# Two output products of a two-layer mixer issued earlier, between the attention heads

### Which function is being tuned?

```python
def hybrid_mixer(h, w_in, ..., w_out):
    proj = h @ w_in
    ...
    o_dn = gated_deltanet(dn_q, dn_k, dn_v, dn_z, dn_a, dn_b, ...)   # chunks of 64, triangular solve, state
    o_fx = forgetting_attention(fx_q, fx_k, fx_v, fx_f, ...)
    o_pl = pool_mixer(pl_x, pool_w, pool_scale)
    return jnp.concatenate([o_dn, o_fx, o_pl], axis=-1) @ w_out
```

### Which lines change?

The products of pool tile 6 are issued after the last head's transposes, ahead of the first chunk, and those of tile 7 ahead of the state; the first output weight tile is split into its high part two heads earlier on ScalarE, and its low part is asked for one head earlier on VectorE.

```diff
@@ TensorE
                         if s + EARLY == LEVELS:
+                            pe.wait_ge(*after("scores_read", AH + XH + NH * (l + 1) - 2))
+                            pe.wait_ge(*after("pt_copied", AH + XH + NH * (l + 1) - 2))
+                            pe.wait_ge(*after("pool_split", l))
+                            out_slots.append(weights("wout2"))
+                            out_rows(0, out_slots[0][1], (6,), (0, 1), first=True)
                             first_chunk()
                         if s + EARLY == LEVELS + 1:
+                            out_rows(0, out_slots[0][1], (7,), (0, 1))
                             first_state()
...
+                    out_slots = []
+                    attention(AH + XH + NH * l, NH, scores2, pair_outs("fx_o", (l,), FV, True), True, between_heads,
+                              True, 1, after_scores=after_scores)
                     pe.wait_ge(*after("scores_read", AH + XH + NH * (l + 1) - 1))
                     pe.wait_ge(*after("pt_copied", AH + XH + NH * (l + 1) - 1))
-                    pe.wait_ge(*after("pool_split", l))
-                    j0, w0 = weights("wout2")
-                    out_rows(0, w0, (6,), (0, 1), first=True)
+                    j0, w0 = out_slots[0]
                     pe.wait_ge(*after("read", "state", l))
...
-                    out_rows(0, w0, (7,), (0, 1))
                     pe.wait_ge(*after("bv1", l))
@@ ScalarE
-                        if s + EARLY == LEVELS:
-                            high(2)
+                        if s + EARLY in (LEVELS - 2, LEVELS):
+                            high(1)
@@ VectorE
-                        if s + EARLY == LEVELS:
-                            low(2)
+                        if s + EARLY in (LEVELS - 1, LEVELS):
+                            low(1)
```

More of the change, by code:

```diff
@@ L1259, in between_heads @@
                         if s + EARLY == LEVELS:
+                            pe.wait_ge(*after("scores_read", AH + XH + NH * (l + 1) - 2))
[3 more added lines that the diff above has]
+                            out_rows(0, out_slots[0][1], (6,), (0, 1), first=True)
                             first_chunk()
                         if s + EARLY == LEVELS + 1:
+                            out_rows(0, out_slots[0][1], (7,), (0, 1))
                             first_state()
-                    attention(AH + XH + NH * l, NH, scores2, pair_outs("fx_o", (l,), FV, True), True, between_heads,
-                              True, 1, after_scores=after_scores)
                     out_bank = {(c, t): banks[2 * t + c] for c in range(2) for t in range(TT)}
```

### What did one profiled run look like?

One profiled execution on the slowest core, in us unless ns is written; L12 is line 12 of the kernel. 1 busy time (PEld: TensorE's weight loads), 2 busy tenths in 40 slices (PEclk: granted clock), 3 DMA queues, 4 the chain that ended last, 5 costly groups with the idle time before them and its releaser, 6 DMA issues.

```text
span 1345.3 us, 21330 instructions
## 1 busy us (share of the span) xinstructions
PE 1312.1 (98%) x7794; PEld 1125.2 (84%) x7794; DVE 1072.7 (80%) x1631; ACT 839.0 (62%) x1237; POOL 102.8 (8%) x102
## 2 busy tenths in 40 slices
PE   8999999999999999999999999899999999999999
PEld 7896798888889987888888998787888888888887
DVE  6999766765758876666666797758999999999998
ACT  5557654443446775454444568535888888888886
POOL 0000000000002140000000012201011010010111
PEclk9999999999999998999999999999999999999999
DMA  9642434565654521255555553039999999999997
GB/s 322 220 157 94 154 128 126 188 189 192 194 196 132 168 76 65 94 188 188 188 188 188 158 166 103 7 131 313 403 362 398 384 378 401 381 377 403 381 375 283
DMA packets 149558, 304.07 MB, mean 226 GB/s; under 512 B 7249, under 2 KB 79341, under 8 KB 149357
## 3 DMA queue, kind: packets, MB, share of 16 engines
q1 hardware_dynamic: 146736, 294.53, 62.0%
q0 software_dynamic: 2192, 7.87, 2.4%
q10 hardware_dynamic: 556, 0.67, 0.2%
HBM read 295.70 MB, written 7.34 MB: 225 GB/s over the span
## 4 chain that ended last, share of the span: by engine, by line
PE 86%; DVE 10%; ACT 3%; issue 1%; DMA 0%; SPq 0%; POOL 0%; DVEq 0%; ACTq 0%
PE bank L569 20%; PE bank L571 19%; PE bank L570 19%; PE bank L627 10%; PE bank L631 5%; DVE weights_split L2296 3%; DVE arena L2515 2%; PE bank L1212 1%; DVE features_split L2376 1%; PE bank L757 1%; PE bank L1479 1%; PE bank L724 1%; PE bank L1140 1%; PE bank L1098 1%; PE bank L1171 1%
## 5 line engine op out<-in xcount | busy, mean ns | idle before, releaser
L1692 ACT ACTIVATE weights_split<-weights 128x1024 fp32r<-128x1024 f32 (+4 forms) x266 | 258.4, 1022 | 235.1 <-PE bank L571 151.1
L2296 DVE TENSOR_TENSOR weights_split<-weights,weights_split 128x1024 fp32r<-128x1024 f32 (+4 forms) x258 | 294.8, 1184 | 127.6 <-ACT weights_split L1692 127.4
L569 PE MATMUL bank<-weights_split,features_split 128*128 128x512 f32 (+3 forms) x560 | 216.6, 387 | 1.0 <-DVE features_split L2314 0.8
L571 PE MATMUL bank<-weights_split,features_split 128*128 128x512 f32 (+3 forms) x560 | 212.6, 380 | 0.0
L570 PE MATMUL bank<-weights_split,features_split 128*128 128x512 f32 (+3 forms) x560 | 212.5, 379 | 0.0
L569 PE MATMUL bank<-weights_split,hidden_split 128*128 128x512 f32 x376 | 147.4, 392 | 0.0
L570 PE MATMUL bank<-weights_split,hidden_split 128*128 128x512 f32 x376 | 146.5, 390 | 0.0
L571 PE MATMUL bank<-weights_split,hidden_split 128*128 128x512 f32 x376 | 146.4, 389 | 0.0
L627 PE MATMUL bank<-features_split,weights_split 128*128 128x512 f32 x560 | 140.1, 392 | 0.3 <-DVE weights_split L2296 0.3
L3190 DVE TENSOR_TENSOR weights_split<-weights,weights_split 128x1024 fp32r<-128x1024 f32 x96 | 113.7, 1220 | 13.3 <-ACT weights_split L2118 11.2
L569 PEld LDWEIGHTS bank<-weights_split,features_split 128*128 128x128 f32 x560 | 105.8, 189 | 18.6 <-DVE features_split L2314 1.2
(11 more groups left out here) (442 smaller groups left out, 2472.7 us busy)
## 6 DMA issues: line engine op xcount, KB each, us to landing
weights<-in_moe_gate_dram SPq DMA_DIRECT2D x34, 1024.0 KB, 9.3
weights<-in_moe_down_dram SPq DMA_DIRECT2D x24, 1024.0 KB, 11.2
weights<-in_w_in_dram SPq DMA_DIRECT2D x20, 1024.0 KB, 5.3
weights<-in_w_up_dram SPq DMA_DIRECT2D x16, 1024.0 KB, 5.4
weights<-in_w_down_dram SPq DMA_DIRECT2D x16, 1024.0 KB, 5.0
moe_weights_in_normed<-in_moe_up_dram SPq DMA_DIRECT2D x16, 1024.0 KB, 10.2
moe_weights<-in_moe_up_dram SPq DMA_DIRECT2D x16, 1024.0 KB, 9.4
moe_weights_in_residual<-in_moe_gate_dram SPq DMA_DIRECT2D x16, 1024.0 KB, 8.9
```

The costliest lines, as they stand in the source:

```text
L569: pe.matmul(ps, lhs(0), rhs(0), start=start, stop=False, skip_group_check=shared)
L571: return pe.matmul(ps, lhs(1), rhs(0), start=False, stop=stop, skip_group_check=shared)
L1692: do(act.activation(split_flat(j)[:, 0, part], raw_flat(j)[:, part], ACT.Copy), "hi", j, b)
L2296: do(dve.tensor_tensor(split_flat(j)[:, 1, part], raw_flat(j)[:, part], split_flat(j)[:, 0, part].bitcast(F32), ALU.subtract), "lo", j)
```

### How long did it take before?

| what | value |
| --- | --- |
| median of three runs (lowest to highest) | 1347.32 us (1344.5 to 1347.6) |
| the profiled execution | 1347.19 us, span 1345.3 us |
| TensorE busy | 1312.1 us, 98% of the span |
| VectorE, ScalarE busy | 1072.7 us, 839.0 us |
| chain that ended last | TensorE 86%, VectorE 10%, ScalarE 3% |
| eight output products of heads 2 and 3 (from 523.00 us) | 0.88 us |
| ScalarE's wait before it copies the last level's product (523.12 us) | 2.33 us |

### What did the forecast say?

Most of the chain of waits was taken to lie on TensorE. Layer 0's steps summed to 543.2 against 542.94 us before, +0.3 us, with up to +0.5 in layer 1; forecast 1348.3 us, range 1344.5 to 1352.0.

### Did it help?

Run time went up by 0.78%.

The changed kernel took 1354.51 us (median of five runs, 1352.89 to 1357.94) against 1347.32 us. The recorded ratio is 1.0078, 95% interval 1.0058 to 1.0098; the quotient of the two medians is smaller, 1.0053, and the record does not say where the difference comes from. The kernel is slower by less than 1%, and lies outside the range. The execution profiled after took 1352.89 us, 5.7 us more than the one profiled before. It is the fastest of the five, with a mean granted clock of 0.988; the slowest, 1357.94 us, had 0.985.

The account below looks back on a forecast made before the run.

Parts of the forecast that it names:

- +0.3 and +0.5 us in the two layers: Changed stage: layer 0's sum ends at 543.2 against 542.94 us before, +0.3 us; layer 1 gives up to +0.5.
- The early split on ScalarE is free: ScalarE: the first output weights' high half moves to about 519.3 to 521.3 us, free given 2.33 us idle shortly afterwards.
- TensorE's wait ahead of the last head's transposes is not filled: TensorE: the 2.41 us wait stands before the last transposes, tile 6 follows them, so it is not filled.
- The two new waits: TensorE: about 1.75 us before tile 6 for the low halves, 1.4 us for VectorE's value difference; 3.1 us together.
- The full clock comes back early, behind tile 6 and the first chunk: TensorE: 5.3 us of unbroken work brings the full clock at 535.2 us, some 3.5 us earlier than before.
- are about paid back by the earlier clock: Changed stage: two new waits, 3.1 us, roughly offset by the full clock's return some 3.5 us earlier.
- The rival: TensorE: the 1.75 us wait holds the clock low through the first outputs, up to 3.4 us a layer, 1354 us; slower 0.19.

### Why was the prediction wrong?

The prediction was 1348.3 us, no change that counts; the change measured 1354.51 us, a ratio of 1.0078. (Its terms, +0.3 and +0.5 us in the two layers, add up to 1348.1 us; nothing hangs on the 0.2.)

**The main cause** is two waits of TensorE that the new order opens in each layer: 1.48 us for the low halves of the output weights ahead of tile 6, and 1.31 us for VectorE's value difference ahead of the second chunk's values, 2.8 us a layer and 5.6 us in all. In the two profiled executions the stage grew by 6.0 us over both layers and the span by 5.8 us. That the waits are the cause is shown by taking them away. With tile 6 behind the first chunk, which covers the first wait, the ratio to the kernel before fell from 1.0078 to 1.0036. With tile 7 alone put back behind the state products, which covers the second, it was 1.0055. With both covered while both tiles stay early (tile 6 behind the first chunk, tile 4 moved in front of the second wait, tile 5 into tile 4's old place) it was 1.0011, interval 0.9995 to 1.0028: the loss is gone. The waits' length does not account for all of it: the medians differ by 7.2 us, and the ratio of 1.0078 stands for some 10 us. The five runs of the change had a mean granted clock of 0.985 to 0.988, the runs of the kernel before (beside the experiments) 0.989 to 1.000, so a lower clock has a share; what it was in the stage is not known for runs without a trace.

**The early split on ScalarE is free: held.** It ran from 518.87 us. An inversion step ahead of it and the last head's transposes behind it both start 0.31 us sooner than in the trace before (517.52 against 517.83, 527.30 against 527.61), so nothing was lost between them.

**TensorE's wait ahead of the last head's transposes is not filled, as tile 6 stands behind them: held.** It is 2.41 us in both traces.

**The two new waits: held in size.** Forecast were 1.75 and 1.4 us; 1.48 and 1.31 us were measured.

**The full clock comes back early, behind tile 6 and the first chunk: held as far as it went.** Forecast at 535.2 us, it came at 534.19 us, where it came at 538.88 us before.

**That the two new waits "are about paid back by the earlier clock" is the step that failed.** The sum ended at the start of the second chunk's values, where it was nearly right: from the last transposes to there it is 15.79 us after (543.09 - 527.30) and 15.33 us before, +0.46 us against a forecast of +0.3. It took for granted that the clock then stays up. But it had fallen again at 541.02 us, while TensorE was still at the state products, so that the second chunk's twelve products took 2.82 us instead of 1.30, and tile 4 took 2.38 us (545.92 to 548.30) instead of 1.45 (544.24 to 545.69): 2.45 us a layer given back. In all TensorE worked 10.86 us at the lower level against 10.24 us before, so the clock returned nothing and the waits stood in full: 1.48 + 1.31 + half of 0.62 is 3.1 us, beside 2.9 us measured in layer 0 and 3.1 us in layer 1.

**The rival named 1354 us, and for another reason.** It had the wait ahead of tile 6 hold the clock low right through the first outputs; here the clock had risen by then and fell later, so that its number came near is luck. That course is possible, though: with tile 7 between the first outputs and the state products the clock stayed low for 27 us in layer 0 of the profiled execution, and that kernel's median was 1359.49 us.

Two explanations of the second fall were tried and neither held alone. It came without any wait when tile 7 stood behind the state products and no 512-column product ahead of them, and it came with the second wait when such products stood ahead. With them on both sides it stayed away in both layers, but the first low stretch was longer (13.65 us against 10.24 before) and the ratio was 1.0047 with the first wait left, so the second fall by itself was not the price. With tile 7 put back alone there were two stretches in each layer, 10.24 and 3.41 us, together the same 13.65 us, and the ratio was 1.0055, which cannot be told from 1.0047.

What stays open is what brought the second fall, and how much of the loss over all runs is the clock's: the profiled run of the change was the fastest of its five, 1.6 us below their median. That the order with both waits covered is any faster than the kernel before is not shown either.

### What carries over to other kernels?

Moving two pieces of work forward filled no wait here, as the only one near (2.41 us) stands ahead of their new places, and it opened two. So before moving, list what each piece needs (here a weight half that was ready 2.3 us after the operand of the step ahead) and which later wait it used to cover. Both lists are in the trace of the kernel before. A gain from an earlier clock should not be set against a wait unless the sum follows the clock to the point where both orders meet again.

### What did the runs show of the hardware?

The granted clock fell although TensorE was not waiting. With tile 7 put back alone behind the state products it fell at 542.1 us, and the profile, in which the ends of products are modelled, has TensorE busy for all of 538.8 to 545.5 us; what had run since the rise at 538.7 us was the end of the first outputs, the 24 state products (2.43 us, 64 x 64) and the start of one 512-column product. The Trainium skill ("TensorE: Matmul & The Clock Gate", section "HAM oscillation — how this bites in real kernels") describes the fall as what idle gaps of TensorE bring. In every trace here the clock fell within 1.4 us of the end of the wait ahead of the last transposes (2.40 or 2.41 us), which agrees in kind, though that section speaks of longer gaps. The fall without a gap does not agree, and there the measurement decides.

The rise is not a matter of the order alone. In one execution of the kernel with tile 7 between the first outputs and the state products the same instructions left the lower level after 10.2 us in layer 1 (879.6 to 889.9 us) and after 27.3 us in layer 0 (528.1 to 555.4 us), where the state products took 4.53 us instead of the 2.44 us of layer 1. The same page of the Trainium skill, section "What's actually happening", says that how many products run slow before the rise varies from run to run of the same kernel; the two layers of this one execution differ in that way too.
